# Grouped-query attention on head pairs, with a transposed output and the q/k norm on VectorE

**Trace summary.** One profiled execution on the slowest core, in us unless ns is written; L12 is line 12 of the kernel. 1 busy time (PEld: TensorE's weight loads), 2 busy tenths in 40 slices (PEclk: granted clock), 3 DMA queues, 4 the chain that ended last, 5 costly groups with the idle time before them and its releaser, 6 DMA issues.

```text
span 2354.5 us, 23146 instructions
## 1 busy us (share of the span) xinstructions
PE 1933.0 (82%) x8990; PEld 989.4 (42%) x8990; DVE 595.3 (25%) x1079; ACT 367.9 (16%) x600; POOL 251.6 (11%) x409
## 2 busy tenths in 40 slices
PE   2999966999999787787788479958996888888884
PEld 1445664664445533232333135655784222222221
DVE  1315776320113500000000223593113100000002
ACT  1321215120001000000000135233101000000001
POOL 1000056000000200000001100071000100000000
PEclk7899987559999799989999789986797889999997
DMA  8853210012235999999999831210325699999994
GB/s 305 267 190 117 72 36 18 1 46 97 83 107 215 362 407 406 408 413 412 413 410 414 306 111 54 107 36 18 143 87 220 263 419 419 419 416 416 419 414 183
DMA packets 117058, 568.18 MB, mean 241 GB/s; under 512 B 14688, under 2 KB 16992, under 8 KB 84224
## 3 DMA queue, kind: packets, MB, share of 16 engines
q1 hardware_dynamic: 95008, 517.27, 55.2%
q0 software_dynamic: 13504, 36.33, 4.9%
q10 hardware_dynamic: 8480, 13.64, 1.6%
HBM read 552.42 MB, written 21.07 MB: 244 GB/s over the span
## 4 chain that ended last, share of the span: by engine, by line
PE 55%; DMA 28%; DVE 7%; POOL 4%; issue 2%; ACT 2%; SPq 1%; DVEq 0%; POOLq 0%; ACTq 0%
PE ps L554 52%; DMA ring<-in_w_up 26%; PE ps L729 2%; POOL scr L1622 1%; DMA ring<-in_w_ada 1%; POOL scr L1635 1%; DVE scr L1173 1%; DVE scr L1175 1%; DVE scr L1275 1%; POOL scr L1647 1%; POOL scr L1636 1%; DMA scr<-moe_inputs,scr 1%; SPq L526 1%; DMA scr<-expert_outputs,scr 0%; DVE scr L1543 0%
## 5 line engine op out<-in xcount | busy, mean ns | idle before, releaser
L554 PE MATMUL ps<-ring,scr 128*32 128x512 f32 (+2 forms) x2240 | 592.6, 649 | 132.7 <-DMA ring<-in_w_up 128.7
L554 PE MATMUL ps<-scr 128*128 128x128 f32 (+6 forms) x2408 | 515.9, 467 | 86.4 <-DVE scr L1516 38.2
L554 PEld LDWEIGHTS ps<-ring,scr 128*32 128x32 f32 (+2 forms) x2240 | 187.8, 140 | 532.2 <-issue 470.5
L554 PEld LDWEIGHTS ps<-scr 128*128 128x128 f32 (+3 forms) x2408 | 284.5, 192 | 231.3 <-issue 163.4
L554 PE MATMUL ps<-xT,ring 128*128 128x512 f32 (+1 forms) x896 | 330.6, 526 | 8.3 <-ACT scr L967 4.6
L1512 DVE TENSOR_TENSOR scr<-scr,ps 128x256 f32<-128x256 f32 x64 | 27.0, 421 | 881.4 <-ACT scr L1080 881.4
L554 PEld LDWEIGHTS ps<-xT,ring 128*128 128x128 f32 x896 | 173.6, 195 | 158.2 <-issue 145.9
L554 PE MATMUL ps<-ring,xT 128*128 128x512 f32 (+1 forms) x448 | 170.3, 536 | 2.9 <-DVE scr L1185 2.9
L1080 ACT ACTIVATE scr<-ps 128x256 f32<-128x256 f32 x64 | 24.6, 384 | 648.2 <-PE ps L554 648.2
L554 PEld LDWEIGHTS ps<-ring,xT 128*128 128x128 f32 x448 | 84.2, 191 | 77.8 <-issue 71.7
L1692 POOL COPY scr<-scr 64x1 int32 (+3 forms) x64 | 11.5, 179 | 836.1 <-PE ps L835 788.3
(11 more groups left out here) (225 smaller groups left out, 1248.4 us busy)
## 6 DMA issues: line engine op xcount, KB each, us to landing
scr<-in_w_down SPq DMA_DIRECT2D x64, 2048.0 KB, 23.2
ring<-in_w_gate SPq DMA_DIRECT2D x64, 2048.0 KB, 17.5
ring<-in_w_up SPq DMA_DIRECT2D x64, 2048.0 KB, 22.9
ring<-in_w_ada SPq DMA_DIRECT2D x24, 2048.0 KB, 12.9
ring<-in_w_in SPq DMA_DIRECT2D x20, 2048.0 KB, 8.7
scr<-mod_rows POOLq DMA_DIRECT2D x24, 512.0 KB, 9.6
ring<-in_w_out SPq DMA_DIRECT2D x4, 2048.0 KB, 10.6
expert_outputs<-scr ACTq DMA_DIRECT2D x64, 128.0 KB, 8.1
```

The costliest lines, as they stand in the source:

```text
L554: return pe.matmul(o, a, b, start=first, stop=last)
```

**Old kernel.**

| what | value |
|---|---|
| time, median of 3 | 2354.37 us (2353.66 to 2356.01) |
| profiled execution: own time | 2356.35 us |
| profiled execution: span | 2354.5 us |
| TensorE busy | 1933.0 us (82%) |
| VectorE / ScalarE / GpSimd busy | 595.3 / 367.9 / 251.6 us |
| mean granted clock | 0.874 |
| chain that ended last | TensorE 55%, DMA 28%, VectorE 7%, GpSimd 4% |

**Computes.**

```python
B_HEADS = 8; B_KV_HEADS = 2; B_HD = 64; D_MODEL = 1024

def attend(q, k, v):
    s = jnp.einsum('bkgqd,bkld->bkgql', q, k).astype(F32) * (B_HD ** -0.5)
    p = jax.nn.softmax(s, axis=-1).astype(v.dtype)
    return jnp.einsum('bkgql,bkld->bkgqd', p, v)

# in gqa_mixer: per head
q = rmsnorm(to_heads(qz, B_HEADS), q_norm_g)      # over the 64 values of a head
k = rmsnorm(to_heads(kz, B_KV_HEADS), k_norm_g)
v = to_heads(vz, B_KV_HEADS)
ql = apply_rope(ql, cos, sin); kl = apply_rope(kl, cos, sin)   # latent tokens only

# in trunk_layer
h = h + g1 * ((sigmoid(z8) * (ya @ w_up_a) + sigmoid(z9) * (yb @ w_up_b)) @ w_out)
```

**Modification.** Heads j (of key head 0) and j + 4 (of key head 1) form a pair. q is stored pair by pair, so that one 128x128 transpose yields both heads of a pair in partitions 0 to 63 and 64 to 127. Each step makes two score matmuls, one in the upper and one in the lower half of the array's rows, in different PSUM banks. The probabilities are scaled by the inverse row sum before they are turned; v is then the stationary operand, the turned probabilities move, and the two heads land in the two halves of the partitions, that is, turned already; `w_up_b` is loaded with its rows in the same order. The transposes of the attention output are gone, and those of the recurrence's output come after the first merge gate. ScalarE copies the turned probabilities and also squares q and k as they leave PSUM; VectorE does the sums, gains, rotation and scaling of q and k between the state gaps and the state products. The inverse roots are an Ln and an Exp on ScalarE. GpSimd no longer takes part. The core of the diff (removed lines that the functions above show are mostly left out):

```diff
-        kT = area(92, 96).rearrange("p (h t) -> p h t", h=B_KV)
+        kT = area(92, 94)
+        sqk = area(92, 94).rearrange("p (t n) -> p t n", t=NT)
+        sqq = area(94, 102).rearrange("p (t n) -> p t n", t=NT)
+        turned_tmp = area(94, 98)
...
-        aT = area(8, 16).rearrange("p (k t) -> p k t", k=4)
+        aT = area(24, 32).rearrange("p (k t) -> p k t", k=4)
         bT = area(0, 8).rearrange("p (k t) -> p k t", k=4)
-        probs = area(24, 28).rearrange("p (b n) -> p b n", b=2)
-        probsT = area(28, 32).rearrange("p (b n) -> p b n", b=2)
-        qT = area(56, 72).rearrange("p (h t) -> p h t", h=B_HEADS)
+        probs = area(48, 56).rearrange("p (b v n) -> p b v n", b=2, v=B_KV)
+        probsT = area(32, 48).rearrange("p (b v n) -> p b v n", b=4, v=B_KV)
+        qT = area(8, 16).rearrange("p (j t) -> p j t", j=GROUP)
...
+                    if name == "up_b":
+                        for kv in range(B_KV):
+                            src = w_up_b[L][kv * GROUP * HD:(kv + 1) * GROUP * HD].rearrange("(j d) n -> d j n", d=HD)
+                            sp.dma_start(slot3(slot, GROUP)[kv * HD:(kv + 1) * HD], src).then_inc(loaded[slot], 16)
+                        continue
...
+                pe.wait_ge(*qk_ready.at(L, 1))
+                for t in range(NT):
+                    ins = pe.transpose(ps[:, 4, tk(t)], bkv[:, t, 0:P], ident)
+                ins.then_inc(qk_turned.sem, 1)
+                for i, t in enumerate(tiles):
+                    if i >= 3:
+                        pe.wait_ge(*qk_copied.at(L, i - 2))
+                    for j in range(GROUP):
+                        ins = pe.transpose(ps[:, 4 + (i + 1) % 4, tk(j)], bq[:, t, tk(j)], ident)
+                    ins.then_inc(qk_turned.sem, 1)
...
+                steps = [(t, j) for t in tiles for j in range(GROUP)]
                 keys = [(LAT0 if t < LAT0 else NT) for t, _ in steps]
...
+                def scores(i):
+                    t, j = steps[i]
+                    if i >= 2:
+                        pe.wait_ge(*probs_ready.at(L, i - 1))
+                    for kv in range(B_KV):
+                        own = slice(kv * HD, (kv + 1) * HD)
+                        ins = mm(ps[:, 4 + 2 * (i % 2) + kv, 0:keys[i] * P], qT[own, j, tk(t)], kT[own, 0:keys[i] * P],
+                                 True, True)
+                    ins.then_inc(scores_done.sem, 1)
+                def turn_probs(i):
+                    pe.wait_ge(*probs_scaled.at(L, i + 1))
+                    if i:
+                        pe.wait_ge(*probs_copied.at(L, i))
+                    for kv in range(B_KV):
+                        for kc in range(keys[i]):
+                            ins = pe.transpose(ps[:, kv, tk(kc)], probs[:, i % 2, kv, tk(kc)], ident)
+                    ins.then_inc(probs_turned.sem, 1)
+                def attend(i):
+                    t, j = steps[i]
+                    pe.wait_ge(*probs_copied.at(L, i + 1))
+                    if j == 0 and i >= 2 * GROUP:
+                        pe.wait_ge(*attn_ready.at(L, i // GROUP - 1))
+                    for kc in range(keys[i]):
+                        for kv in range(B_KV):
+                            own = slice(kv * HD, (kv + 1) * HD)
+                            ins = mm(ps[own, 2 + (i // GROUP) % 2, tk(j)], bkv[:, kc, P + kv * HD:P + (kv + 1) * HD],
+                                     probsT[:, i % 4, kv, tk(kc)], kc == 0, kc == keys[i] - 1)
+                    ins.then_inc(attended.sem, 1)
+                pe.wait_ge(*qk_copied.at(L, 1 + nt))
+                scores(0)
+                scores(1)
+                pe.wait_ge(*mix_ready.at(L, nt))
+                for i in range(len(steps)):
+                    turn_probs(i)
+                    if i + 2 < len(steps):
+                        scores(i + 2)
+                    if i:
+                        attend(i - 1)
+                attend(len(steps) - 1)
+                def turn_mix():
+                    pe.wait_ge(*probs_copied.at(L, len(steps)))
+                    for i, t in enumerate(tiles):
                         if i >= 2:
...
+                            pe.wait_ge(*mix_copied.at(L, i - 1))
+                        for k in range(4):
+                            ins = pe.transpose(ps[:, i % 2, tk(k)], gz[:, t, tk(k)], ident)
+                        ins.then_inc(mix_turned.sem, 1)
...
+                        if n == 0:
+                            turn_mix()
+                            pe.wait_ge(*mix_copied.at(L, nt))
+                        if n == KD:
+                            pe.wait_ge(*attn_ready.at(L, nt))
...
+                    src = ps[:, 4 + g % 4, 0:n]
+                    if name == "bq":
+                        if L == 0 and t == 0:
+                            act.wait_ge(*mod_stored.at(0, 128))
+                        src = src.rearrange("p (v j d) -> p v j d", v=B_KV, j=GROUP)
+                        act.activation(sqq[:, t, :].rearrange("p (j v d) -> p v j d", v=B_KV, j=GROUP), src, ACT.Square)
+                        ins = act.copy(bq[:, t, :].rearrange("p (j v d) -> p v j d", v=B_KV, j=GROUP), src)
+                    else:
+                        if name == "bkv":
+                            act.activation(sqk[:, t, :], src[:, 0:P], ACT.Square)
+                        ins = act.copy({"i": v, "gz": gz, "bkv": bkv}[name][:, t, :], src)
+                    ins.then_inc(projection_evacuated.sem, 1)
...
+                link(act.activation(qst[:, 2, :], qst[:, 1, :], ACT.Ln))
+                act.activation(qst[:, 3, :], qst[:, 2, :], ACT.Exp, scale=-0.5).then_inc(qk_root.sem, 1)
...
+                def copy_probs(i, nk):
+                    act.wait_ge(*probs_turned.at(L, i + 1))
+                    if i >= 4:
+                        act.wait_ge(*attended.at(L, i - 3))
+                    act.copy(probsT[:, i % 4, :, 0:nk], ps[:, 0:B_KV, 0:nk]).then_inc(probs_copied.sem, 1)
+                nks = [(LAT0 if t < LAT0 else NT) * P for t in tiles for _ in range(GROUP)]
+                for i, nk in enumerate(nks):
                     act.wait_ge(*scores_max.at(L, i + 1))
                     if i >= 2:
                         act.wait_ge(*probs_turned.at(L, i - 1))
-                    act.activation(probs[:, i % 2, 0:nk], ps[:, 4 + i % 2, 0:nk], ACT.Exp, bias=mxs[:, 1, i:i + 1],
...
+                    for kv in range(B_KV):
+                        n = B_KV * i + kv
+                        ins = act.activation(probs[:, i % 2, kv, 0:nk], ps[:, 4 + 2 * (i % 2) + kv, 0:nk], ACT.Exp,
+                                             bias=mxs[:, 0, n:n + 1], accum_out=mxs[:, 1, n:n + 1])
+                    ins.then_inc(probs_ready.sem, 1)
+                    if i:
+                        copy_probs(i - 1, nks[i - 1])
+                copy_probs(len(nks) - 1, nks[-1])
...
+                nh = nt * B_HEADS
+                nkv = NT * B_KV
+                dve.wait_ge(*projection_evacuated.at(L, 12 + NT + 2 * nt + NT))
+                dve.wait_ge(*gain_rows_in.at(L, 48))
+                q4 = bq[:, t0:NT, :].rearrange("p t (h d) -> p (t h) d", d=HD)
+                k4 = bkv[:, :, 0:P].rearrange("p t (h d) -> p t h d", d=HD)
+                if L:
+                    link(dve.memset(qst[:, 1, :], 1.0))
+                dve.tensor_reduce(qst[:, 0, 0:nkv], sqk.rearrange("p t (h d) -> p (t h) d", d=HD), AX.X, ALU.add)
+                link(dve.tensor_reduce(qst[:, 0, nkv:nkv + nh], sqq[:, t0:NT, :].rearrange("p t (h d) -> p (t h) d", d=HD),
+                                       AX.X, ALU.add))
+                dve.tensor_scalar(qst[:, 1, 0:nkv + nh], qst[:, 0, 0:nkv + nh], 1.0 / HD, EPS,
+                                  ALU.mult, ALU.add).then_inc(qk_mean.sem, 1)
+                gq = qkg[:, 0, :].unsqueeze(1).broadcast_to([P, nh, HD])
+                dve.scalar_tensor_tensor(q4, q4, HD ** -0.5, gq, ALU.mult, ALU.mult)
+                gk = qkg[:, 1, :].unsqueeze(1).unsqueeze(1).broadcast_to([P, NT, B_KV, HD])
+                link(dve.tensor_tensor(k4, k4, gk, ALU.mult))
+                lat = NT - LAT0
+                for src, n in ((bq[:, LAT0:NT, :], B_HEADS), (bkv[:, LAT0:NT, 0:P], B_KV)):
+                    a = src.rearrange("p t (h d) -> p t h d", d=HD)
+                    s3 = turned_tmp[:, 0:lat * n * HD].rearrange("p (t h d) -> p t h d", t=lat, d=HD)
+                    w = [P, lat, n, AXIS // 2]
+                    for hf in range(2):
+                        for ax in range(2):
+                            c1 = AXIS * ax + hf * AXIS // 2
+                            c2 = AXIS * ax + (1 - hf) * AXIS // 2
+                            sn = cst[:, C_SIN:C_SIN + lat * HD].rearrange("p (t d) -> p t d", t=lat)[:, :, c1:c1 + AXIS // 2]
+                            ins = dve.tensor_tensor(s3[:, :, :, c1:c1 + AXIS // 2], a[:, :, :, c2:c2 + AXIS // 2],
```

(149 more changed lines are left out.)

18 lines of the change are left out of this document (3 added, 15 removed).

**Predicted.** Attention was taken as bound by TensorE at the low clock. Sums ran from 2354 - 78 - 8 + 6 = 2274 us (low clock) to 2354 - 118 - 8 + 6 = 2234 us (high clock); predicted 2252 us, range 2228 to 2295.

**Outcome.** Change in run time: -3.4%.

The changed kernel takes 2275.4 us (median of 4, 2272.08 to 2277.71) against 2354.74 us before: a ratio of 0.9662 (0.9645 to 0.9679), 79 us faster. Repeated later it took 2277.1 us (2275.80 to 2278.30), and the kernel before 2354.9. Among 18 timed executions of the kernel before, three took 2318 to 2321 us at a mean granted clock of 0.89 in place of 0.875; comparisons here are made between medians, and against those three executions the change saves 43 to 46 us and not 79.

What follows compares the result with a forecast made beforehand.

Steps and rivals of the forecast that it cites:

- Attention is bound by TensorE at the low clock: Attention before the change: TensorE always busy at clock 0.50, about 2.6 us a 256-key step and 4.6 us a 512-key step.
- Column halves run together, and I expect the same of row halves: Paired score and value matmuls: array halves overlap as in the expert, so a 512-key pair takes 5.5 us, not 9.2.
- 60% for a return of the clock: Attention with the array fuller: 60% chance that TensorE's clock returns to 2.4 GHz, the saving then 118 us, not 78.
- The loop of maximum, exponentials, scaling and transposes sets about 3.4 and 2.1 us a pair: Attention at 2.4 GHz: this loop sets 3.4 us a 512-key pair and 2.1 us a 256-key pair, saving 118 us.
- low-clock sum of 2274 us: Whole kernel if attention stays at 1.2 GHz: 2354 - 78 - 8 + 6 = 2274 us.
- The ends add about 8 us: End of attention: no transposes of its output and an earlier first merge gate save about 8 us.
- The norm's move costs 3 us net a layer: q/k norm from GpSimd to VectorE: about 13 and 10 us of work, mostly returned, 3 us net a layer lost.
- 2375 us: Strongest slower case: halves take turns, v's stationary loads lie bare, the norm's 23 us lie on the path; slower 0.03.

**Why the prediction was nearly right, and where its sum failed.**

**The main cause is TensorE's clock.** Before, attention kept TensorE busy all the time at a granted clock of 0.50 (1.2 GHz). A kernel that was the one before in all but this, that its score matmuls filled all 128 rows of the array (half of them with zeros) in place of 64, had a clock of 1.00 in attention and took 2266.1 us against 2354.4: 88 us, more than the whole change's 79. A 512-key head fell from 4.65 to 2.19 us. The changed kernel fills the rows with a second head, and its 512-key pairs run at nearly the same clock (0.94 in the first layer).

In the changed kernel itself the saving on two 512-key heads, from 9.30 to 4.47 us, splits in three if it is taken in this order. With both heads' scores in the same 64 rows, one after the other, a pair cost 7.98 us while the clock was 0.50, which is 1.3 us less than two heads before. The same pair cost 5.31 us once the clock was 1.00: 2.7 us are the clock's. Side by side in two row halves it is 4.47 us: 0.8 us more. That half-row kernel took 2314.8 us, so 39 us of the change's 79 hang on filling the rows, side by side included; the other 40 include a clock that came back late there too.

The Trainium skill, "TensorE: Matmul & The Clock Gate", section "What's actually happening", says the gate follows how busy the engine has been recently, and that there are two levels. The two levels agree with the windows; busy alone doesn't, as TensorE was 100% busy by the profile at 0.50, and 71% busy (19.27 of 27 us) at 0.94. By busy time alone attention would have run at 2.4 GHz before; as an estimate, the kernel before would then have taken about the 2266 us of the one with filled rows, and the change would have taken nothing off it.

**"Attention is bound by TensorE at the low clock": right.** Steps of 2.6 and 4.6 us were read from the windows, 2.51 and 4.65 us in the timeline.

**"Column halves run together, and I expect the same of row halves": right, but small.** Four score records (two matmuls) take 1.08 us side by side and 1.73 us in turn. With scores and values both in turn, over full rows, the changed kernel took 2288.5 us: 13 us more, some 10 of them from the order and the rest from clearing the rows of zeros. The Trainium skill, same page, section "Part 3: Packing small matmuls — row/col tiling", says matmuls in different row groups overlap; this case's 1.08 against 1.73 us agrees.

**"60% for a return of the clock": it came back, but late.** In the first profile the 256-key pairs of the first layer ran at 0.60 on average, and the 512-key pairs at 0.94. In a second profile of the same kernel it rose to 1.00 after two 256-key pairs.

**"The loop of maximum, exponentials, scaling and transposes sets about 3.4 and 2.1 us a pair": this step failed.** At the high clock a 512-key pair cost 4.47 us and a 256-key pair 2.80 us; at the low one a 256-key pair cost 3.78 us, where 2.9 was forecast. The loop was drawn with the wrong members. The exponentials aren't in it; what is in it is VectorE's fixed order (maximum of the next pair, then scaling) and TensorE's (transposes, then scores of the pair after): transposes 1.09, scores 1.08, maximum 1.23, inverse and scaling about 1.0. With one swap in TensorE's order, scores ahead of the transposes, a 512-key pair cost 3.11 us, a 256-key pair 1.8 us, and the kernel took 2245.8 us, 30 us less. That the time fell on the low-clock sum of 2274 us is a coincidence: the high clock came, and the loop took back what it gave.

**"The ends add about 8 us": too much.** The transposes between the last value matmul and the merge's first gate (some 6 us in the first layer) are gone from there, but 3.2 us came back as the recurrence's own transposes inside the merge: 2.5 to 3 us a layer are left.

**"The norm's move costs 3 us net a layer": too little.** With norm and rotation back on GpSimd the changed kernel took 2263.3 us, so the move costs 12 to 14 us. The work was sized nearly right, 14.3 us in the first layer and 11.2 in the second against 13 and 10. What failed is that most of it would be returned. From the state gaps to the first turned probabilities the changed kernel takes 5 to 6 us longer in the first layer (57.8 and 58.2 against 52.4 us) and some 8 us longer in the second (49.8 and 49.5 against 41.2). Faster level steps returned 2 to 3 us in the second layer; in the first they returned 0.4 us in one profile and 3.5 in the other. A part of the rest isn't placed.

**"2375 us" for the strongest way to a slower kernel:** the terms named, 2354 and the norm's 23, give 2377.

Left open: why the clock comes back at all, late, when the pairs' scores fill 64 rows only (0.50 up to about 469 us, 0.98 after; 2314.8 us), and why it comes back some 14 us sooner in one execution of the changed kernel than in another. The filled rows are shown to be enough for the high clock, not to be the only way to it.

**What to carry to other kernels.**

When TensorE is busy all the time in a window and its granted clock is 0.50, don't count matmuls first: fill the idle rows, even with zeros, and look at the clock again. It was worth 88 us here for an edit of a few lines, before any pairing, and that kernel was 9 us faster than the whole rewrite. And once two engines hand work back and forth, price the loop in the order in which each engine issues it, with every member that waits behind another; an order swap on one engine (30 us) was worth more than running the halves side by side (at most 13 us).

**What the runs showed of the hardware.**

- In the kernel before, the granted clock of attention depended on how many rows the score matmuls filled, with the same number of matmuls and moving columns: 0.50 with 64 rows, 1.00 with 128, of which half of one operand was zeros. In the changed kernel with its scores in 64 rows it was 0.50 for 65 us of attention and 0.98 after.
- In two executions of the changed kernel the clock rose some 28 and some 8 us after the first turned probabilities of the first layer.
- The clock was 0.94 with TensorE idle 29% of the time, and 0.50 with it never idle.
- Two 64-row score matmuls of 512 columns in different row halves took 1.08 us at the high clock. They took 1.73 us when each filled all rows, and 1.93 us when both lay in the same half.
- With GpSimd working beside it, in the kernel before, VectorE's four level operations of 512 columns took up to 1.2 us each in the second layer, against 0.6 to 0.7 us in the changed kernel, without it; with the norm put back on GpSimd they took up to 1.2 us again.
